# The softmax scaling of a step's two query blocks: two GpSimd instructions joined into one

**Trace summary.** The page is one execution under the profiler, slowest core; times in us unless marked ns, Lnnn a source line. Parts: engine busy times, 40 slices in busy tenths (PEclk is TensorE's granted clock), DMA queues, the critical chain, the costliest instruction groups (busy, mean ns, idle before and its releaser), DMA issues.

```text
span 1219.2 us, 17525 instructions
## 1 busy us (share of the span) xinstructions
PE 1179.2 (97%) x5928; PEld 966.3 (79%) x5928; DVE 683.4 (56%) x1005; ACT 529.6 (43%) x839; POOL 570.2 (47%) x342
## 2 busy tenths in 40 slices
PE   5999999999999999899999999999999999988998
PEld 3888888888888888687887887878878788767887
DVE  7544323322324335858668677686776867876641
ACT  6311111111112122475765756757667476575510
POOL 6232222231333453466556475665656746654420
PEclk8999999999999999999999999999999999989999
DMA  6111111111111221111000110101001101002142
GB/s 207 35 52 52 52 52 52 34 52 52 46 57 70 86 88 53 39 41 35 26 29 19 35 35 16 36 18 35 18 17 35 35 18 34 18 18 70 52 152 90
DMA packets 19408, 59.76 MB, mean 49 GB/s; under 512 B 3760, under 2 KB 3760, under 8 KB 19376
## 3 DMA queue, kind: packets, MB, share of 16 engines
q1 hardware_dynamic: 19232, 59.34, 14.6%
q10 hardware_dynamic: 144, 0.00, 0.0%
HBM read 50.68 MB, written 8.65 MB: 49 GB/s over the span
## 4 chain that ended last, share of the span: by engine, by line
PE 82%; DVE 9%; issue 4%; ACT 3%; DMA 1%; ACTq 0%; POOL 0%; DVEq 0%; SPq 0%
PE ps L379 64%; PE ps L505 6%; PE ps L487 5%; PE ps L460 4%; DVE neg_max L1108 2%; DVE newton L1162 2%; DVE h_lo L972 1%; DVE newton L1158 1%; DVE newton L1160 1%; PE ps L528 1%; PE ps L467 1%; DMA x_t<-in_x 1%; DVE pt_lo L1121 1%; ACT y L900 0%; PE ps L652 0%
## 5 line engine op out<-in xcount | busy, mean ns | idle before, releaser
L379 PE MATMUL ps<-h_hi,w_hi 128*128 128x512 f32 x1160 | 473.1, 408 | 18.2 <-DVE h_lo L972 13.5
L379 PE MATMUL ps<-h_hi,w_lo 128*128 128x512 f32 x1160 | 456.5, 394 | 0.0
L379 PE MATMUL ps<-h_lo,w_hi 128*128 128x512 f32 x1160 | 454.2, 392 | 0.0
L1321 POOL TENSOR_TENSOR w_lo<-w_raw,w_hi 128x1024 fp32r<-128x1024 f32 x81 | 201.4, 2486 | 286.5 <-ACT w_hi L675 286.2
L379 PEld LDWEIGHTS ps<-h_hi,w_hi 128*128 128x128 f32 x1160 | 219.7, 189 | 59.4 <-DVE h_lo L972 9.6
L379 PEld LDWEIGHTS ps<-h_hi,w_lo 128*128 128x128 f32 x1160 | 218.9, 189 | 48.1
L379 PEld LDWEIGHTS ps<-h_lo,w_hi 128*128 128x128 f32 x1160 | 220.1, 190 | 35.6 <-issue 0.5
L675 ACT ACTIVATE w_hi<-w_raw 128x1024 fp32r<-128x1024 f32 x81 | 85.6, 1057 | 258.1 <-PE ps L379 256.2
L1368 POOL TENSOR_TENSOR p_big<-p_big,rdenom 128x1024 f32<-128x1024 f32 (+1 forms) x64 | 101.3, 1583 | 86.0 <-DVE rdenom L1116 85.9
L1121 DVE TENSOR_TENSOR pt_lo<-ps,pt_hi 128x512 fp32r<-128x512 f32 x160 | 105.6, 685 | 58.5 <-ACT pt_hi L796 57.8
L1368 POOL TENSOR_TENSOR p_small<-p_small,rdenom 128x768 f32<-128x768 f32 (+1 forms) x64 | 77.9, 1218 | 122.2 <-DVE rdenom L1116 121.2
(11 more groups left out here) (136 smaller groups left out, 1446.4 us busy)
## 6 DMA issues: line engine op xcount, KB each, us to landing
w_raw<-in_w_cin SPq DMA_DIRECT2D x32, 512.0 KB, 3.3
w_raw<-in_w_ain SPq DMA_DIRECT2D x32, 512.0 KB, 3.3
x_t<-in_x SPq DMA_DIRECT2D x8, 512.0 KB, 9.4
w_raw<-in_w_cout SPq DMA_DIRECT2D x8, 512.0 KB, 3.3
x_dram<-x_t SPq DMA_DIRECT2D x8, 512.0 KB, 2.6
w_raw<-in_w_aout SPq DMA_DIRECT2D x8, 512.0 KB, 4.3
out<-y SPq DMA_DIRECT2D x7, 512.0 KB, 6.9
qn<-x_dram SPq DMA_DIRECT2D x4, 512.0 KB, 3.5
```

The source lines that it names most:

```text
L379: last = mm(ps[:, bank, :], st[:, slot, k, :], mov[:, k, halves(h)], start=(k == 0 and st is w_hi and mov is mov_hi), stop=(k == end and s ...
L1321: TT(w_lo[:, slot, :, :], w_raw[:, slot, :, :], w_hi[:, slot, :, :].bitcast(F32), ALU.subtract).then_inc(s_wlo, 1)
```

**Old kernel.**

| | us |
|---|---|
| time, median of 3 runs (lowest to highest) | 1221.99 (1220.79 to 1222.37) |
| profiled execution: span (no separate time was recorded for it) | 1219.2 |
| TensorE matmul (PE) busy | 1179.2 (97%) |
| VectorE (DVE) busy | 683.4 (56%) |
| ScalarE (ACT) busy | 529.6 (43%) |
| GpSimd (POOL) busy | 570.2 (47%) |
| POOL, scaling of p_big, 64 instructions | 101.3 |
| POOL, scaling of p_small, 64 instructions | 77.9 |

**Computes.**

```python
def _attn_layer(x, norm_g, w_in, b_f, q_g, k_g, w_out):
    h = _rmsnorm(x, norm_g)
    proj = jnp.einsum('bsd,de->bse', h, w_in)      # q | k | v | gate | forget
    ...
    q = _rmsnorm(to_heads(q), q_g); k = _rmsnorm(to_heads(k), k_g)
    c = jnp.cumsum(log_sigmoid(f_logit), axis=-1)
    s = jnp.einsum('bhqd,bhkd->bhqk', q, k) * scale + c[..., :, None] - c[..., None, :]
    p = jax.nn.softmax(jnp.where(causal, s, neg), axis=-1)
    o = jnp.einsum('bhqk,bhkd->bhqd', p, v)
    return x + jnp.einsum('bse,ed->bsd', o * jax.nn.silu(z), w_out)
```

**Patch.** The two scalings of a step become one instruction over both parities, with a broadcast of the two reciprocals. It waits for the reciprocal of parity 1, stands where the scaling of parity 1 stood, and adds 2 to its semaphore. The waits that counted the scaling of parity 0 are lowered to the step before.

```diff
-            def normalise(it, i, par):
+            def normalise(it, i):
+
                 pair = it - 1
                 w = 2 * P * (STEPS[i][1] + 1)
-                col = 2 * (i % 2) + par
-                pool.wait_ge(s_rd, 16 * pair + 2 * i + par + 1)
-                p = (p_big if i % 2 == 0 else p_small)[:, par, 0:w]
-                TT(p, p, rdenom[:, col:col + 1].broadcast_to([P, w]), ALU.mult).then_inc(s_pn, 1)
+                col = 2 * (i % 2)
+                pool.wait_ge(s_rd, 16 * pair + 2 * i + 2)
+                p = (p_big if i % 2 == 0 else p_small)[:, :, 0:w]
+                TT(p, p, rdenom[:, col:col + 2].unsqueeze(2).broadcast_to([P, 2, w]), ALU.mult).then_inc(s_pn, 2)
...
-                    if att:
-                        normalise(it, i, 0)
                     if att and i == 1 and proj:
-                        pool.wait_ge(s_pn, 16 * it - 13)
+                        pool.wait_ge(s_pn, 16 * it - 14)
                         stack_k_lo(it - 1, 1)
...
                     if not proj and i == 2:
-                        pool.wait_ge(s_pn, 16 * it - 11)
+                        pool.wait_ge(s_wlo, N_AOUT + 2)
                         stack_k_lo(it - 1, 1)
                     if proj and i == 7:
                         if att:
-                            pool.wait_ge(s_pn, 16 * it - 1)
+                            pool.wait_ge(s_pn, 16 * it - 2)
...
                     if att:
-                        normalise(it, i, 1)
+                        normalise(it, i)
```

**After the run.** Run time went up by 4.5%.

The changed kernel takes 1276.17 us (median of 4 runs, 1272.51 to 1278.17) against 1221.39 us for the kernel before in the same rounds: 4.5% slower, ratio 1.0449, interval 1.0431 to 1.0467. The forecast was 1240 us, with a range up to 1251. The profiled execution's span grew by 54.9 us, from 1219.2 to 1274.1.

What follows compares the result with a forecast made beforehand. The prediction took TensorE, busy 97% of the span, to bound the kernel. Waits of 2.5 us a pair over seven to eight pairs added 18 to 20 us, less a little absorbed by other waits: 1240 us, range 1230 to 1251.

Steps and rivals of the forecast that it cites:

- GpSimd work that TensorE does not wait for costs nothing: On GpSimd: 64 instructions fewer, about 0.2 us fixed cost each, some 12 us in all, off TensorE's path.
- The shorter rows have more slack than they lose: In steps with rows shorter than 1024, the later scaling stays within the slack before the transposes, adding nothing.
- Half of the scaling no longer runs early, and the transposes wait for it: Rows of 1024: joined scaling takes 3.6 us undisturbed; transposes wait about 0.8 and 1.4 us in a pair.
- The squares behind it cost 0.3 us more: At the second 1024-row step, squares follow the scaling on GpSimd; their matmul, already waiting 0.59 us, waits 0.3 us more.
- The fixed cost saved: Per removed GpSimd instruction, about 0.2 us, estimated from 1.04 us for 512 elements and 1.89 us for 1024.

**Why the prediction was wrong.**

**The main cause.** The scaling joined over both parities is a GpSimd instruction nearly twice as long, and VectorE's operations with two large operands in SBUF that come behind it stand still until it ends. Where they could read one operand from PSUM instead, joining cost 21.5 us (1204.55 to 1226.04); where they could not, it cost 54.8 us (1221.39 to 1276.17). So some 33 us, three fifths of the loss, are VectorE held by GpSimd, with what follows from it, and 21.5 us are probabilities that are ready later. Joining in single steps divides it in the same way: 31.4 us from the one step whose waits are all for VectorE, 23.1 us from the two steps in which the transposes wait. (With the PSUM operand the kernels compute another q and k, but the row maximum next in line took 0.68 us as ever.)

**"GpSimd work that TensorE does not wait for costs nothing": this step failed.** The change left GpSimd with 9.2 us less work, and VectorE's busy time rose from 683.4 to 725.5 us with the same instructions. Two groups of operations, the end of the normalisation of q and k, make 37 of these 42 us, before and then after (from 530 us on; count | busy us, mean ns):

```profile
L1162 DVE SCALAR_TENSOR_TENSOR newton<-newton,y 128x512 f32<-128x512 f32 x28 | 32.2, 1151 | 1.0
L1164 DVE SCALAR_TENSOR_TENSOR kn<-kn,gk,newton 128x512 f32<-128x512 f32 x14 | 15.1, 1082 | 0.5
```

```profile
L1162 DVE SCALAR_TENSOR_TENSOR newton<-newton,y 128x512 f32<-128x512 f32 x28 | 55.1, 1968 | 1.0
L1164 DVE SCALAR_TENSOR_TENSOR kn<-kn,gk,newton 128x512 f32<-128x512 f32 x14 | 29.2, 2085 | 0.5
```

The sign was there to read before the change: L1162 took 1.15 us on average, and L1160, of the same shape but with one operand in PSUM, 0.69 us; and a scaling of 1024 columns took 2.37 us in step 4 where it took 1.89 in step 0. The forecast noted the 2.37 and did not ask why.

**"The shorter rows have more slack than they lose": this step failed.** It is true of what was compared, the end of the scaling and the start of the transposes: no transposing matmul waited for p_small in the changed kernel. It is false of the engine beside it. In step 5, with rows of 768, the scaling of 1.83 us became one of 3.05; of the two operations above, L1162 was held until it ended, L1164 until the next GpSimd instruction (w_lo, 2.83 us) ended too, and the row maximum began 6.6 us behind the reciprocal of parity 1 (847.66 to 854.28) instead of 3.3 us (822.46 to 825.78). TensorE waited 2.89 to 2.91 us in each of the seven pairs, and then ran at 1.2 GHz, some 3 us in six of them and twice that in one, which cost another 1.7 us each time (3.4 once). With the scaling joined in step 5 alone, and all others apart, the kernel took 1252.18 us against 1220.79: 31.4 us from a step for which the forecast had nothing.

**"Half of the scaling no longer runs early, and the transposes wait for it": right, in mechanism and size.** Estimated were 3.6 us for the joined instruction and waits of 0.8 and 1.4 us in steps 0 and 4, which have rows of 1024; measured were 3.60, 0.90 and 1.49. The forecast summed this to 18 to 20 us. With the scaling joined in these two steps alone the kernel took 1243.86 us, 23.1 us more; with VectorE freed of the holding, all eight steps joined cost 21.5 us.

**"The squares behind it cost 0.3 us more": right in kind, half in size.** Their wait grew from 0.59 to 0.73 us.

**The sum.** Of the 7.4 us that a pair lost, 0.90 + 1.49 = 2.4 us were forecast as such; 2.91 us is the wait of step 5, 1.7 us the low clock behind it, 0.4 us a smaller wait for VectorE in step 3 and 0.1 us the squares, 7.5 in all. Seven pairs make 52 of the 54.8 us. The forecast's 2.5 us a pair had the terms for lateness and squares nearly right and put the others at nothing.

**Lateness or length?** The rival was that only the later start of half the work counts. Two separate instructions, both behind the second reciprocal and so just as late, took 1249.94 us, 26 us less than the joined one: an operation of VectorE got in between the halves. What is left of the loss there, 29 us, is more than the 21.5 us of lateness: TensorE waited 26.8 us for scaled rows in that run, against 19.7 us with the joined scaling and VectorE reading PSUM, as the two halves took longer than the joined one (3.71 us instead of 3.05 in step 5), and in three pairs it lost 1.7 us at the lower clock. Other waits were shorter; the 7 us are not divided exactly.

**What to carry to other kernels.**

An instruction that is off the critical path still occupies what it shares with others: before a GpSimd instruction is made longer or moved, look at which VectorE operations with two SBUF operands run beside it, and what stands behind them on VectorE. In a trace such holding is no idle time; it shows as one shape with several durations (0.69 to 3.25 us here), and a VectorE whose busy time grows with the same instructions. Two short instructions can be better than one long one, since the other engine gets in between: here they gave 26 us back. The fixed cost saved, an estimated 0.2 us each, brought no time that shows.

**What the runs showed of the hardware.**

A VectorE operation with two SBUF operands of 512 columns ended 0.55 us behind the GpSimd instruction that was running, however long that was (2.39 us beside one of 3.05, 3.25 beside one of 4.01), and the next in line was held by the GpSimd instruction after that. With one of the two operands in PSUM it took 0.69 to 0.75 us beside the same instructions. It seems to work both ways: the joined scaling took 4.01 us instead of 3.60 where a VectorE operation with two SBUF operands had begun 0.14 us ahead of it (L1158, 833.69 to 834.38); no run took that operation away. With one operand of two operations in PSUM even the kernel before was 15.6 us faster (1204.55 us), with a part of the normalisation left out: an operand's place is worth a look in its own right.

The length of TensorE's wait did not decide alone whether its granted clock fell. Behind the same wait of 2.89 to 2.91 us it fell to 0.50 in all seven pairs of the changed kernel, but in only five of seven with the scaling joined in step 5 alone. With two late instructions, the wait of 1.98 to 2.08 us in a pair was followed by a fall in three of seven. Stretches of TensorE (stretch, us, busy us and matmuls, granted clock), first a fall behind 2.08 us idle, then none behind 2.91 us:

```profile
908.00:910.97 2.97, 0.89 (x5) 1.00 0.00 0
910.97:912.00 1.03, 1.03 (x5) 0.51 0.00 0
912.00:914.00 2.00, 2.00 (x8) 0.50 0.00 0
```

```profile
845.06:847.97 2.91, 0.00 (x2) 1.00 0.00 0
847.97:850.00 2.03, 2.03 (x14) 1.00 0.00 0
```

What decides it, no run here shows. The executions of the changed kernel spread with it: 1272.51 us at a mean clock of 0.987, 1278.17 us at 0.976.
